# Ten column blocks of an input projection: from full products to five pairs of seven half-size products

**Profile.** One profiled execution on the slowest core, in us unless ns is written; L12 is line 12 of the kernel. 1 busy time (PEld: TensorE's weight loads), 2 busy tenths in 40 slices (PEclk: granted clock), 3 DMA queues, 4 the chain that ended last, 5 costly groups with the idle time before them and its releaser, 6 DMA issues.

```text
span 1683.7 us, 20879 instructions
## 1 busy us (share of the span) xinstructions
PE 1665.9 (99%) x7597; PEld 1373.4 (82%) x7597; DVE 1255.4 (75%) x1494; ACT 795.3 (47%) x1066; POOL 451.8 (27%) x270
## 2 busy tenths in 40 slices
PE   9999999999999999999999999999999999999998
PEld 7788788888787888888888888888888888788786
DVE  6478791369999888888888889889827936777654
ACT  5667741236854343434334454555332327566531
POOL 4223222100015554555544000004432442200000
PEclk9999999999999999999999999999999999999999
DMA  7111112063412232222322974752322231020351
GB/s 265 52 48 37 50 51 76 25 213 97 166 51 78 85 98 76 75 84 79 98 75 88 331 269 148 252 189 68 100 88 63 87 88 32 23 66 26 114 217 75
DMA packets 161098, 176.99 MB, mean 105 GB/s; under 512 B 13566, under 2 KB 114692, under 8 KB 161028
## 3 DMA queue, kind: packets, MB, share of 16 engines
q1 hardware_dynamic: 158708, 167.67, 30.7%
q10 hardware_dynamic: 2320, 8.39, 1.3%
HBM read 140.38 MB, written 35.65 MB: 105 GB/s over the span
## 4 chain that ended last, share of the span: by engine, by line
PE 92%; DVE 5%; ACT 1%; issue 1%; DMA 1%; DVEq 0%; SPq 0%; ACTq 0%
PE ps L962 31%; PE ps L2601 26%; PE ps L2555 19%; PE ps L2847 5%; PE ps L2832 3%; PE ps L2497 1%; PE ps L2683 1%; PE ps L2886 1%; PE ps L2804 1%; DVE pt_lo L2374 1%; PE ps L2521 1%; DVE prob L2331 1%; PE ps L2820 1%; DMA x_tok<-in_x 1%; ACT pt_hi L1646 0%
## 5 line engine op out<-in xcount | busy, mean ns | idle before, releaser
L985 POOL TENSOR_TENSOR w_lo<-w_raw,w_hi 128x1024 fp32r<-128x1024 f32 x52 | 138.0, 2655 | 594.1 <-ACT w_hi L1097 592.2
L2601 PE MATMUL ps<-hop_hi_P,wop_hi_P 128*128 128x512 f32 x672 | 263.4, 392 | 3.9 <-DVE u L1974 2.5
L2601 PE MATMUL ps<-hop_lo_P,wop_hi_P 128*128 128x512 f32 x672 | 262.5, 391 | 0.0
L2601 PE MATMUL ps<-hop_hi_P,wop_lo_P 128*128 128x512 f32 x672 | 262.4, 390 | 0.0
L991 POOL TENSOR_TENSOR wop_lo_P<-pair_sum,wop_hi_P 128x512 fp32r<-128x512 f32 x90 | 136.0, 1511 | 356.3 <-ACT wop_hi_P L1108 356.3
L962 PE MATMUL ps<-h_hi,w_hi 128*128 128x512 f32 x688 | 214.1, 392 | 0.0
L962 PE MATMUL ps<-h_hi,w_lo 128*128 128x512 f32 x688 | 211.9, 389 | 0.0
L962 PE MATMUL ps<-h_lo,w_hi 128*128 128x512 f32 x688 | 211.9, 389 | 0.0
L2601 PEld LDWEIGHTS ps<-hop_hi_P,wop_hi_P 128*128 128x128 f32 x672 | 126.7, 189 | 32.4 <-DVE u L1974 3.3
L962 PEld LDWEIGHTS ps<-h_hi,w_hi 128*128 128x128 f32 x688 | 128.2, 188 | 30.1 <-issue 4.3
L962 PEld LDWEIGHTS ps<-h_hi,w_lo 128*128 128x128 f32 x688 | 129.2, 188 | 26.9
(11 more groups left out here) (386 smaller groups left out, 3402.1 us busy)
## 6 DMA issues: line engine op xcount, KB each, us to landing
pair_raw<-in_w_up SPq DMA_DIRECT2D x48, 512.0 KB, 4.9
w_raw<-in_w_in SPq DMA_DIRECT2D x46, 512.0 KB, 3.9
dn_raw<-gu_park SPq DMA_DIRECT2D x84, 256.0 KB, 3.9
dn_raw<-in_w_down SPq DMA_DIRECT2D x60, 256.0 KB, 3.1
gu_park<-up_cv SPq DMA_DIRECT2D x24, 512.0 KB, 2.6
out_raw<-in_w_out SPq DMA_DIRECT2D x30, 256.0 KB, 2.9
x_tok<-in_x SPq DMA_DIRECT2D x4, 1024.0 KB, 8.1
x_park<-xs SPq DMA_DIRECT2D x1, 4096.0 KB, 13.2
```

Source lines behind the costliest of these rows:

```text
L985: nc.gpsimd.tensor_tensor(lo[:, :], raw[:, :], hi[:, :].bitcast(f32), ALU.subtract).then_inc(w_lo_done, 1)
L2601: mm = nc.tensor.matmul(dst, w[q][:, k, :], x[q][:, k, :], start=a, stop=b, skip_group_check=True)
```

**Old kernel.**

| | before |
|---|---|
| median of 3 runs | 1685.24 us (1684.15 to 1686.25) |
| the profiled execution | 1685.45 us |
| its span in the profile | 1683.7 us |
| TensorE (PE) busy | 1665.9 us, 99% of the span |
| VectorE (DVE) busy | 1255.4 us, 75% |
| ScalarE (ACT) busy | 795.3 us, 47% |
| GpSimd (POOL) busy | 451.8 us, 27% |
| granted TensorE clock | 0.997 of full speed |
| chain that ended last | PE 92%, DVE 5% |

**Computes.**

```python
h = x @ w_in                                   # (1024 x 1024) @ (1024 x 2368)
x_q, x_kv, k_rope_raw, gate_a, u_pool, gate_b = jnp.split(h, splits, axis=-1)   # 512, 256, 64, 512, 512, 512
...
ang = positions.astype(jnp.float32)[..., None] * inv_freq        # 32 frequencies
return jnp.cos(ang).astype(dtype), jnp.sin(ang).astype(dtype)
...
q = (rms_norm_2(x_q, q_norm_g) @ w_uq)
kv = (rms_norm_2(x_kv, kv_norm_g) @ w_ukv)
y_a = mla_branch(...) * jax.nn.silu(gate_a)
# pool_branch: means of u over windows of 2, 4, 8, 16 positions, less u, times pool_w, times pool_scale
y_b = pool_branch(u_pool, pool_w, pool_scale) * jax.nn.silu(gate_b)
```

**Modification.** The pooling and pooling gate blocks and the rope keys now come first, as full blocks of 48 matmuls. The ten blocks of latents and gates follow as five pairs. A pair is 256 output channels, seen as a 2 x 2 arrangement of (half of the channels of x, one of the two blocks); with x cut likewise by channels and positions, seven products (P1 to P7) take the place of eight. Each has 4 channel tiles x 3 products, 12 matmuls of 512 columns, so 84 for a pair. The operands of P3, P5, P6 and P7 are sums of weight blocks; those of P4 to P7 on the other side are sums of parts of x. VectorE makes the sums, the three parts of every operand are split as before, and VectorE and ScalarE put the seven results together (four banks, two for a pair in turn). The angles are reduced and their sine and cosine taken for 32 frequencies with the positions in four quarters on the partitions, 128 x 256; they are parked in DRAM and spread from there. The rope keys are parked in DRAM too. The transposes for the residual go into one PSUM bank instead of two, between the pooling blocks.

```diff
-N_POOL = N_IN2 + Q_TILES + KV_TILES
-N_GATE = N_POOL + 2 * len(WINDOWS)
-N_KR = N_GATE + HEADS
+N_POOL = N_IN2
+N_KR = N_POOL + 2 * len(WINDOWS)
...
+        quarter = SEQ // 4
+        trig_i = at("trig_i", S0 + 4 * TILE, [quarter], i32)
+        trig_n = at("trig_n", S0 + 4 * TILE, [quarter])
+        angle = at("angle", S0 + 4 * TILE + 1024, [quarter])
...
+        IN_RUN = ("P1", "P6", "P5", "P2", "P7")
+        IN_ORDER = [(q, 0) for q in IN_RUN]
+        for n in range(IN_PAIRS - 1):
+            IN_ORDER += [("P1", n + 1), ("P4", n), ("P3", n)] + [(q, n + 1) for q in IN_RUN[1:]]
+        IN_ORDER += [("P4", IN_PAIRS - 1), ("P3", IN_PAIRS - 1)]
...
+            for n in range(IN_PAIRS):
+                if n == 0:
+                    sp.wait_ge(block_done, N_KR)
+                else:
+                    sp.wait_ge(wop_lo_done, in_made("P4", n - 1))
+                    sp.wait_ge(pair_sum_done, 4 * PAIRS + 4 * n)
+                for f in range(2):
+                    sp.dma_start(in_raw[f][:, :, :], w2_v[:, :, IN_COLS[n][f]:IN_COLS[n][f] + P]).then_inc(pair_in[0], 16)
+            sp.wait_ge(wop_lo_done, in_made("P3", IN_PAIRS - 1))
+            sp.wait_ge(product, in_run("P5", IN_PAIRS - 1))
...
+            def in_low(q, n):
+                pool.wait_ge(wop_hi_done, in_made(q, n))
+                nc.gpsimd.tensor_tensor(in_lo[q][:, :, :], in_weight(q), in_hi[q][:, :, :].bitcast(f32),
+                                        ALU.subtract).then_inc(wop_lo_done, 1)
...
+            def in_high(q, n):
+                if n >= 1:
+                    act.wait_ge(product, in_run(q, n - 1))
+                elif q == "P1":
+                    for parked in res_parked:
+                        act.wait_ge(parked, 16 * NT // 2)
+                elif q == "P2":
+                    act.wait_ge(block_done, read(N_KR))
+                elif q == "P5":
+                    act.wait_ge(w_lo_done, read(N_KR))
+                if q in SUM_OF:
+                    act.wait_ge(pair_sum_done, 4 * PAIRS + 4 * n + SUM_OF[q] + 1)
+                else:
+                    act.wait_ge(pair_in[0], 32 * PAIRS // 2 + 32 * n + 32)
+                nc.scalar.copy(in_hi[q][:, :, :], in_weight(q)).then_inc(wop_hi_done, 1)
...
+            def trig():
+                dve.wait_ge(pos_in, 64)
+                step(V.tensor_copy(trig_n[:, :], trig_i[:, :]))
+                step(V.tensor_scalar(angle[:, :], trig_n[:, :], freq[:, 0:1], None, ALU.mult))
+                for i, t in enumerate((sin_q, cos_q)):
+                    step(V.tensor_scalar(trig_n[:, :], angle[:, :], float(1 / (2 * np.pi)), 0.25 * i, ALU.mult, ALU.add))
+                    step(V.tensor_scalar(trig_n[:, :], trig_n[:, :], ROUND, None, ALU.add))
+                    step(V.tensor_scalar(trig_n[:, :], trig_n[:, :], ROUND, None, ALU.subtract))
+                    src = angle
+                    for part in (TWO_PI_A, TWO_PI_B, TWO_PI_C):
+                        step(V.scalar_tensor_tensor(out=t[:, :], in0=trig_n[:, :], scalar=-part, in1=src[:, :],
+                                                    op0=ALU.mult, op1=ALU.add))
+                        src = t
+                    step(V.tensor_scalar(t[:, :], t[:, :], float(np.pi / 2) * i, 3.1415925, ALU.add, ALU.min))
+                    V.tensor_scalar(t[:, :], t[:, :], -3.1415925, None, ALU.max).then_inc(red_done, 1)
+            def mix_sum(q):
+                b11, b12 = (lambda h: xs[:, 2 * h:2 * h + 2, T1]), (lambda h: xs[:, 2 * h:2 * h + 2, T2])
+                b21, b22 = (lambda h: xs[:, 4 + 2 * h:6 + 2 * h, T1]), (lambda h: xs[:, 4 + 2 * h:6 + 2 * h, T2])
+                x0, x1, op = {"P5": (b12, b11, ALU.subtract), "P7": (b22, b12, ALU.subtract),
+                              "P6": (b11, lambda h: ix_raw("P7", h), ALU.add),
+                              "P4": (b21, lambda h: ix_raw("P6", h), ALU.subtract)}[q]
+                if q == "P6":
+                    dve.wait_ge(tok_t, NT)
+                for h in range(2):
+                    if q in ("P6", "P4"):
+                        dve.wait_ge(hop_sum, 8 + 2 * IX.index("P7" if q == "P6" else "P6") + h + 1)
+                    V.tensor_tensor(ix_raw(q, h), x0(h), x1(h), op).then_inc(hop_sum, 1)
+            def mix_low(q):
+                for h in range(2):
+                    dve.wait_ge(hop_hi_done, 14 + 2 * IX.index(q) + h + 1)
+                    hi, lo = ix_parts(q, slice(2 * h, 2 * h + 2))
+                    V.tensor_tensor(lo, ix_raw(q, h), hi.bitcast(f32), ALU.subtract).then_inc(hop_lo_done, 1)
+            def in_weight_sums(n):
+                a11, a12, a21, a22 = in_raw[0][:, 0:4, :], in_raw[0][:, 4:8, :], in_raw[1][:, 0:4, :], in_raw[1][:, 4:8, :]
+                s1, s2, s3, s4 = (in_sum[:, j] for j in range(4))
+                dve.wait_ge(pair_in[0], 32 * PAIRS // 2 + 32 * n + 32)
+                if n == 0:
+                    dve.wait_ge(pl_lo, len(WINDOWS))
+                for j, (out, x0, x1, op) in enumerate(((s1, a21, a22, ALU.add), (s2, s1, a11, ALU.subtract),
+                                                       (s3, a11, a21, ALU.subtract), (s4, a12, s2, ALU.subtract))):
+                    if n >= 1:
+                        dve.wait_ge(wop_lo_done, in_made(("P5", "P6", "P7", "P3")[j], n - 1))
+                    if j in (1, 3):
+                        dve.wait_ge(pair_sum_done, 4 * PAIRS + 4 * n + (1 if j == 1 else 2))
+                    V.tensor_tensor(out, x0, x1, op).then_inc(pair_sum_done, 1)
...
+            def in_second_sum(n):
+                dve.wait_ge(s1c_done, PAIRS + n + 1)
+                dve.wait_ge(product, in_run("P6", n))
+                if n >= 1:
+                    dve.wait_ge(sums_done, in_sums("C12", n - 1))
+                V.tensor_tensor(iu2[:, :], in_bank(n, "b"), is1c[n % 2][:, :], ALU.add).then_inc(sums_done, 1)
+            def in_third_sums(n):
+                dve.wait_ge(product, in_run("P7", n))
+                V.tensor_tensor(iu3[:, :], in_bank(n, "b"), is1c[n % 2][:, :], ALU.add).then_inc(sums_done, 1)
+                dve.wait_ge(sums_done, in_sums("U3", n))
+                V.tensor_tensor(in_bank(n, "d"), in_bank(n, "c"), iu3[:, :], ALU.add).then_inc(sums_done, 1)
+            def in_result(n, f):
+                if f == 1:
+                    dve.wait_ge(product, in_run("P4", n))
+                    V.tensor_tensor(in_bank(n, "b"), in_bank(n, "b"), is1c[n % 2][:, :], ALU.add).then_inc(sums_done, 1)
+                else:
+                    dve.wait_ge(product, in_run("P3", n))
+                    V.tensor_tensor(in_bank(n, "c"), in_bank(n, "c"), iu2[:, :], ALU.add).then_inc(sums_done, 1)
+                dve.wait_ge(sums_done, in_sums("C21" if f else "C12", n))
+                bank = in_bank(n, f)
+                if n < 3:
+                    i = 2 * n + f
+                    if i == 3:
+                        dve.wait_ge(y_parked, 16 * len(WINDOWS))
+                    elif i == 5:
+                        dve.wait_ge(bd_in, 64 + 3 * 16)
+                    V.tensor_tensor(lat[:, i, :], bank, rstd3[:, :], ALU.mult).then_inc(lat_done, 1)
+                else:
+                    V.tensor_tensor(bank, bank, rstd3[:, :], ALU.mult).then_inc(ga_scaled, 1)
...
+            pooled(0)
+            pool_gate(0)
+            trig()
+            mix_sum("P5")
+            pooled(1)
+            pooled_gate(0)
+            mix_low("P5")
+            pool_gate(1)
+            mix_sum("P7")
+            pooled(2)
+            pooled_gate(1)
+            pool_gate(2)
+            pooled(3)
+            mix_sum("P6")
+            pooled_gate(2)
+            pool_gate(3)
+            mix_sum("P4")
+            mix_low("P6")
+            in_weight_sums(0)
+            mix_low("P7")
+            pooled_gate(3)
+            for parked in res_parked:
+                dve.wait_ge(parked, 16 * NT // 2)
+            dve.wait_ge(block_done, read(N_KR))
+            V.tensor_tensor(kr_out[:, :], ps[0][:, :], rstd3[:, :], ALU.mult).then_inc(kr_scaled, 1)
+            mix_low("P4")
+            in_weight_sums(1)
+            in_second_sum(0)
+            for n in range(IN_PAIRS):
+                in_third_sums(n)
+                if n == 3:
+                    latent_factor(0, T2)
+                    for i in range(Q_TILES):
+                        latent_normed(i)
+                in_result(n, 1)
+                if n == 4:
+                    gate2(3)
+                in_result(n, 0)
+                if n == 3:
+                    gate2(1)
+                    gate2(0)
+                if n + 1 < IN_PAIRS:
+                    in_second_sum(n + 1)
+                if n + 2 < IN_PAIRS:
+                    in_weight_sums(n + 2)
+                if n == 2:
+                    latent_factor(0, T1)
+                if n == 3:
+                    latent_low(0)
+                    latent_low(2)
+            gate2(2)
+            for t in (T1, T2):
```

(218 more changed lines are left out.)

370 lines of the change are left out of this document (209 added, 161 removed).

**After the run.** The kernel now needs 1.8% more time.

| | before | after |
|---|---|---|
| median | 1685.74 us (1684.15 to 1686.88, 4 runs) | 1716.43 us (1715.67 to 1717.27, 4 runs) |
| the profiled execution | 1685.45 us | 1717.27 us |
| its span in the profile | 1683.7 us | 1715.1 us |
| TensorE busy | 1665.9 us, x7597 | 1663.4 us, x7537 |
| VectorE busy | 1255.4 us | 1289.6 us |

The kernel is slower by 1.83% (ratio 1.0183, 95% interval 1.0171 to 1.0195). The 60 matmuls are gone. Yet TensorE's busy time fell by 2.5 us and not by 13.6 us, and its idle time (span less busy) rose from 17.8 to 51.7 us: -13.6 + 33.9 + 11.1 = +31.4 us, the difference of the spans. Some 8 us of the 11.1 are matmuls that took longer: 43 of them, behind the four longest waits, took 18.0 us where 0.227 us each would make 9.8.

What follows compares the result with a forecast made beforehand. The prediction took TensorE to bound the stage: 1685.2 us, less 13.6 us for 60 matmuls, plus 9.5 us of waits, gives about 1681 us. Range 1672 to 1691 us; faster 0.53, within 0.2% 0.22, slower 0.25.

Steps and rivals of the forecast that it cites:

- The gain: In the five pairs, 60 fewer TensorE matmuls at 0.227 us each: 13.6 us, all of it on the path.
- First place: First pair's P1 waits for the last pooled result: VectorE's queue 30.6 us, TensorE's own work 24.5 us; wait 6 us.
- Second place: First pair's P7 waits for a sum queued behind the second pair's weight sums and their load: about 3 us.
- Third place: Query latents' factor and scaling delay a sum in the fourth pair, about 2 us; the last pair's combination 1 us.
- Fourth place: Key factor's reciprocal of 6.5 us, ahead of the first rotation, holds up the query banks for some 3 us.
- Each may be partly hidden, and I count 9.5 of 15: The four TensorE waits come to 15 us in full; each may be partly hidden, so 9.5 us are counted.
- The strongest way to the other side: VectorE's adds take 2 us rather than 1.22 in the crowded stretch; first and third waits double, time 1691 us.

**Why the prediction was wrong.**

The forecast was 1681 us: 13.6 us gained by 60 fewer matmuls, less 9.5 us of waits. The kernel took 1716.43 us, 30.7 us more than before.

The main cause: at both ends of the five pairs VectorE's in-order queue, and GpSimd's behind it, holds what TensorE needs next behind work that it doesn't need yet. TensorE, which had run there without a gap, waited 32.5 us, and behind the four longest waits its clock stood at half. Moving seven small operations of VectorE within its queue, with no work taken away, won back 15.4 us (1716.43 to 1701.04 us). Leaving out the key factor's reciprocals besides won another 5.8 us (to 1695.25 us). That is 21.2 of the 30.7 us. In the forecast's own terms, the miss of 35 us is 24.4 us of idle time (33.9 against 9.5) and 11.1 us of busy time that the sum did not have.

Step by step:

- The gain, 60 matmuls of 0.227 us. It held in number and pace: 7597 matmuls became 7537, and the pairs run almost without waits (0.5 us) from the end of the first pair into the last. With the seven operations moved, the projection ended where it had ended before the change, so that the gain just paid the waits that were left in it.
- First place, the first of the seven products (P1) of the first pair behind the last pooling, forecast 6 us: right place and right chain, 9.25 us measured. The chain from the last pooling to the gating took 33.6 us against 30.6, beside 24.5 us of TensorE's own work as forecast: mixed sums and low parts counted at 2.45 us a pair took 4.56, 2.92 and 4.50 us in three of four cases, while GpSimd made low parts. The Trainium skill, "SBUF — State Buffer", section "SBUF: two separate sides", says that VectorE with two SBUF inputs and GpSimd take turns at one shared pair of ports, each for a whole instruction; the trace fits that, with an add of 3.42 us beside one of 1.23 us in the same pooling, the first while GpSimd's operation of 2.39 us ran. Moving the two sums of x into 6.91 us of idle time that lay just before cut this wait to 3.18 us, and the time by 5.6 us.
- Second place, the first pair's P7, whose sum stood behind the second pair's weight sums and their load, forecast 3 us: right cause, 4.53 us measured. With the sum moved ahead of the load it doesn't need, the wait was gone and the time 6.3 us less.
- Third place, the query latents in the last rounds, forecast 2 and 1 us: 1.62 us ahead of the last pair's P7 and 3.39 us ahead of its P4. The second was mis-sized because two low parts of latents stand ahead of the last pair's third sums, and wait there for ScalarE. The forecast read only the sums themselves. With the two moved behind the sums this wait fell to 0.78 us, but the time by 2.4 us only, as GpSimd was then late by 1.96 us for the first query product.
- Fourth place, the key factor ahead of the rotations, forecast 3 us: 11.1 us of waits behind the pairs (0.26 + 6.57 + 1.51 + 2.73). This is the term furthest off. The forecast followed the factor to VectorE's rotations alone. It missed that GpSimd's low part of the next query weights waits for it as well, in a queue of its own, 6.57 us. The 6.56 us of reciprocals cost 5.8 us of time, measured with the operations moved. Not all of the 11.1 us are the factor's: without the reciprocals, waits of 6.2 us for gate, rotations and low parts were left there.
- A first wait of 2.08 us ahead of the transposes, which now need a bank that the first gate holds, was not in the sum.
- "Each may be partly hidden, and I count 9.5 of 15": the step that failed most plainly. The four places came to 29.9 us, only the 1.62 us below its forecast. They stood one behind another and did not hide one another: the three moves gave 5.6, 6.3 and 2.4 us alone and 15.4 us together. The one thing hidden was GpSimd's lateness behind the wait of 3.39 us, and it was not in the forecast.
- The half clock was not in the sum at all. TensorE's busy time came out 11.1 us above what the matmul count gives, some 8 us of it in 43 slow matmuls. The granted clock was 0.50 in the wait ahead of P1, and its 12 matmuls took 5.20 us instead of 2.7. With the two waits ahead of and within the first pair filled by useless matmuls the clock stayed at 1.00. But the time didn't move (1716.74 us), as the next wait took up most of what was won, so how much of the 11.1 us is net cost stays open. Where a wait of 4.53 us was taken away by order, the time fell by 6.3 us.
- The strongest way to the other side, VectorE slower beside GpSimd, was named with 1691 us. It happened in part, but in the first place it accounts for some 3 us of the 35 by which the forecast was missed.

**What to carry to other kernels.**

Where one engine runs without a gap, removing its work is worth only what the others can follow: go through the other engines' queues at both ends of the changed loop, and take every wait found there in full, unless slack that would hide it is seen in the trace. For each operation ahead of the one that is needed, ask whether the idle time just before could have held it; here four VectorE operations (two mixed sums, in two halves each), one small sum and two low parts, moved and not removed, were worth half of the loss. Follow a late result to every queue that waits for it, not only to the nearest, and allow for a clock that falls around such waits.

**What the runs showed of the hardware that was not expected.**

TensorE's granted clock fell to 0.50 within the wait of 9.25 us and stayed there into the products behind it (12 matmuls in 5.20 us). It was 1.00 throughout where useless matmuls filled most of the wait.

But the length of a wait did not decide the clock behind it. Behind waits of 3.39 to 3.42 us ahead of the last P4 it was at half in three kernels and full in a fourth, the one with useless matmuls some 90 us earlier. Behind waits of 1.93 to 1.97 us ahead of the first query product it fell to half in two kernels and stayed full in a third. Behind waits of some 2.7 us ahead of the first key product it fell in two kernels of six with such a wait. It can also fall after work has begun again: with the two mixed sums moved, six matmuls of P1 went at full pace behind a wait of 3.18 us, and the six after them at 0.43 us each.

VectorE's operation takes much longer when it meets one of GpSimd's than when it doesn't: in one pooling the four adds took 3.42, 1.23, 1.22 and 1.22 us, and only the first met a GpSimd operation, this one:

```profile
1251.09 2.39 POOL L1099 TENSOR_TENSOR w_lo<-w_raw,w_hi 128x1024 fp32r<-128x1024 f32 x1 [7.03 <-ACT w_hi L1247]
```

So the mean of 2.08 us of these adds in the stage mixes two prices, one near 1.22 us and one near 3.42 us.
